# Moving rounded activations from byte 128 to byte 0 modulo 256, and all operands of the peer mix to byte 192

**Profile.** How to read it: one execution, slowest core, us unless ns; L and a number is a source line. 1 busy time by engine, 2 the same in 40 slices (tenths; PEclk the granted TensorE clock), 3 DMA queues, 4 the chain that set the end, 5 groups by cost and what they waited for, 6 DMA issues and landing times. The chain is left out here.

```text
span 3595.8 us, 54182 instructions
## 1 busy us (share of the span) xinstructions
PE 3347.6 (93%) x21481; PEld 3009.1 (84%) x21481; DVE 2520.4 (70%) x3069; ACT 1918.6 (53%) x2116; POOL 106.9 (3%) x56
## 2 busy tenths in 40 slices
PE   5999899899887899999999998997788999999999
PEld 5988899899887688888888878994688999968887
DVE  7766566487754788888888876635654887685554
ACT  3545444263653677677776764633533444554444
POOL 1000000010000011011101100000000000000000
PEclk9999999999997999999999999998899999999999
DMA  7730365458022799999999984540043555305554
GB/s 266 269 129 17 127 243 218 167 183 290 6 101 88 258 369 367 366 363 367 365 367 363 366 312 164 188 169 25 24 164 119 186 182 189 121 1 190 189 191 153
DMA packets 291524, 739.27 MB, mean 206 GB/s; under 512 B 12817, under 2 KB 12818, under 8 KB 285586
## 3 DMA queue, kind: packets, MB, share of 16 engines
q1 hardware_dynamic: 291346, 736.85, 57.6%
HBM read 735.75 MB, written 1.05 MB: 205 GB/s over the span
## 5 line engine op out<-in xcount | busy, mean ns | idle before, releaser
L2233 DVE TENSOR_TENSOR weight_ring_low<-weight_ring,weights_high 128x2048 fp32r<-128x2048 f32 x224 | 508.5, 2311 | 99.5 <-ACT weights_high L2170 98.7
L2170 ACT ACTIVATE weights_high<-weight_ring 128x2048 fp32r<-128x2048 f32 x224 | 415.8, 1908 | 2.2 <-DMA weight_ring<-in_moe_w 2.2
L2098 PE MATMUL psum_all<-weight_ring_low,expert_in_turn_high 128*128 128x512 f32 x896 | 351.3, 392 | 0.0
L3378 PE MATMUL psum_all<-peer_h_high,expert_rows_high 128*128 128x256 f32 x1024 | 286.8, 280 | 5.0 <-DVE expert_rows_low L3426 5.0
L3378 PE MATMUL psum_all<-peer_h_low,expert_rows_high 128*128 128x256 f32 x1024 | 289.6, 283 | 0.0
L3378 PE MATMUL psum_all<-peer_h_high,expert_rows_low 128*128 128x256 f32 x1024 | 286.0, 279 | 0.0
L477 PE MATMUL psum_all<-h_high_projections,high_projections 128*128 128x256 f32 x960 | 272.3, 284 | 12.6 <-DVE h_low_projections L342 10.2
L477 PE MATMUL psum_all<-h_low_projections,high_projections 128*128 128x256 f32 x960 | 273.2, 285 | 0.0
L477 PE MATMUL psum_all<-h_high_projections,weight_ring_low 128*128 128x256 f32 x960 | 269.2, 280 | 0.0
L2233 DVE TENSOR_TENSOR weight_ring_low<-weight_ring,first_weights_high 128x2048 fp32r<-128x2048 f32 x112 | 257.7, 2342 | 2.4 <-issue 2.4
L3400 ACT ACTIVATE expert_rows_high<-expert_rows 128x1024 fp32r<-128x1024 f32 x128 | 135.6, 1061 | 186.0 <-PE psum_all L3378 184.1
(11 more groups left out here) (660 smaller groups left out, 9329.3 us busy)
## 6 DMA issues: line engine op xcount, KB each, us to landing
weight_ring<-in_moe_w SPq DMA_DIRECT2D x336, 1024.0 KB, 5.2
weight_ring<-in_w_in SPq DMA_DIRECT2D x48, 2048.0 KB, 8.6
expert_rows<-in_peer_down SPq DMA_DIRECT2D x128, 512.0 KB, 3.2
expert_rows<-in_peer_up SPq DMA_DIRECT2D x128, 512.0 KB, 3.2
weight_ring<-in_ffn_halves SPq DMA_DIRECT2D x42, 1024.0 KB, 5.9
branch_out<-in_ada_w SPq DMA_DIRECT2D x64, 512.0 KB, 9.8
weight_ring<-in_w_out SPq DMA_DIRECT2D x6, 2048.0 KB, 8.7
weight_ring<-in_ada_w SPq DMA_DIRECT2D x4, 2048.0 KB, 14.0
```

Of the source, the lines that this page charges most:

```text
L2098: mm = pe.matmul(k.ps[:, q, :], x[:, c], w[:, c], start=(c == 0 and n == 0), stop=(c == KC - 1 and n == 2))
L2170: act.activation(high[q][:, h * HALF:(h + 1) * HALF], k.ring[:, q, h * HALF:(h + 1) * HALF], ACT.Copy).then_inc(high_made[q], 1)
L2233: dve.tensor_tensor(k.low[:, q, part], k.ring[:, q, part], high[q][:, part].bitcast(F32), ALU.subtract).then_inc(low_made[q], 1)
L3378: mm = pe.matmul(half(k.ps, 2 * (s % 3)), w, x[:, c], start=(c == 0 and q == 0), stop=(c == KC - 1 and q == 2))
```

**Timings so far.**

| what | before |
|---|---|
| time, median of 3 runs | 3586.8 us (3580.46 to 3599.81) |
| profiled execution | 3597.54 us |
| its span | 3595.8 us |
| TensorE products (PE) | 93% busy, 21481 of them |
| weight loads (PEld) | 84% |
| VectorE (DVE) | 70% |
| ScalarE (ACT) | 53% |
| DMA | 739.27 MB, mean 206 GB/s |
| granted TensorE clock, mean | 0.968 of full speed |
| products 128x128 by 128x256 in projections, feed-forward, branches and first peer pass | 11,904 |
| products 128x128 by 128x512 in the peer mix | 1,536 |

**Task.**

```python
def hybrid_mixer(h, w_in, conv_w, a_log, dt_bias, out_norm, w_up_dn, w_up_sb, w_out):
    proj = h @ w_in
    ...
    y_dn = o.reshape(B, S, DN_V).astype(h.dtype) @ w_up_dn
    ...
    return (g_dn * y_dn + g_sb * y_sb) @ w_out

def swiglu(h, w1, w3, w2):
    return (jax.nn.silu(h @ w1) * (h @ w3)) @ w2

def _peer(hn, w_query, sub_keys, expert_down, expert_up):
    q = (hn @ w_query).reshape(b, s, PEER_HEADS, 2, PEER_QUERY_DIM // 2)
    ...
        u = expert_down[ib]
        act = jax.nn.gelu(jnp.einsum('bld,blhkd->blhk', hb, u), approximate=False)
        coef = (gb * act.astype(F32)).astype(hb.dtype)
        vv = expert_up[ib]
        return jnp.einsum('blhk,blhkd->bld', coef, vv)
```

**Patch.**

`BLOCKS_AT` goes from 128 to 0, so all lined-up blocks, also the results, hidden states and branch outputs, start at phase 0. The high weights of the branches, which lie over the projections, keep phase 64 by a new offset. `peer_h_high` is put at phase 0 with 256 bytes added to stay clear of the rows before it. In the mix, high rows (before at 64) and both coefficient tiles (before at 128) go to the ring's phase 192, at which the low rows are already; a second name, `mix_high`, stands for the rows there.

```diff
-WEIGHTS_AT, BLOCKS_AT, REST_AT = 64, 128, 192
+WEIGHTS_AT, BLOCKS_AT, REST_AT = 64, 0, 192
...
-        high = alias("weights_high", k.proj_at - BLOCKS_AT + WEIGHTS_AT, [P, H, SLOT])
+        high = alias("weights_high", k.proj_at - (BLOCKS_AT - WEIGHTS_AT) % 256, [P, H, SLOT])
...
-        self.h_high = units("peer_h_high", PEER_RAW + PEER_HIGH, 2, F32R, [P, KC, T], (BLOCKS_AT - REST_AT) % 256)
+        self.mix_high = units("expert_rows_mixed", PEER_RAW, PEER_HIGH, F32R)
+        self.h_high = units("peer_h_high", PEER_RAW + PEER_HIGH, 2, F32R, [P, KC, T], (BLOCKS_AT - REST_AT) % 256 + 256)
...
-        self.coef_high = units("peer_coef_high", PEER_RAW + PEER_HIGH, 1, F32R, [P, 4, T], (BLOCKS_AT - REST_AT) % 256)
-        self.coef_low = units("peer_coef_low", PEER_RAW + PEER_HIGH + 1, 1, F32R, [P, 4, T], (BLOCKS_AT - REST_AT) % 256)
+        self.coef_high = units("peer_coef_high", PEER_RAW + PEER_HIGH, 1, F32R, [P, 4, T])
+        self.coef_low = units("peer_coef_low", PEER_RAW + PEER_HIGH + 1, 1, F32R, [P, 4, T])
...
-                    hi, lo = m.high[:, (NK + s) % PEER_HIGH], m.low[:, (NK + s) % PEER_RAW]
+                    hi, lo = m.mix_high[:, (NK + s) % PEER_HIGH], m.low[:, (NK + s) % PEER_RAW]
```

More of the change, by code:

```diff
@@ L3640, in high @@
                     act.wait_ge(k.experts_in[(NK + n) % PEER_RAW], loaded_units(NK + n))
-                    act.activation(m.high[:, (NK + n) % PEER_HIGH], m.raw[:, (NK + n) % PEER_RAW], ACT.Copy).then_inc(high_made, 1)
+                    act.activation(m.mix_high[:, (NK + n) % PEER_HIGH], m.raw[:, (NK + n) % PEER_RAW], ACT.Copy).then_inc(high_made, 1)
                 def coef(n):
@@ L3663, in _ @@
                     dve.wait_ge(high_made, n + 1)
-                    dve.tensor_tensor(m.low[:, (NK + n) % PEER_RAW], m.raw[:, (NK + n) % PEER_RAW], m.high[:, (NK + n) % PEER_HIGH].bitcast(F32),
+                    dve.tensor_tensor(m.low[:, (NK + n) % PEER_RAW], m.raw[:, (NK + n) % PEER_RAW], m.mix_high[:, (NK + n) % PEER_HIGH].bitcast(F32),
                                       ALU.subtract).then_inc(low_made, 1)
```

**Outcome.** New time over old: 0.9899, so faster.

The changed kernel takes 3552.93 us (median of 4 runs, 3550.24 to 3554.92) against 3588.99 us: a ratio of 0.9899, 95% interval 0.9874 to 0.9923, so 36 us less. The profiled executions have spans of 3553.1 and 3595.8 us, 42.7 us apart, more than the medians because that of the kernel before took 8.6 us more than its median and that of the kernel after 2.0 us more than its own. Instructions are the same in number and order. TensorE's busy time falls by 48.9 us (3347.6 to 3298.7) and its idle time rises by 6.2 us, which together make the 42.7 us; VectorE and ScalarE are busy as long as before to within 1 us.

The account below looks back on a forecast made before the run. The prediction took TensorE, busy 93% of the span, as the bound; 18 us from the dense products and 3 us from the mix made about 20 us less, so 3567 us, range 3530 to 3608.

Parts of the forecast that it names:

- What bounds the kernel: Whole kernel: TensorE, busy 93% of the span, bounds it; only the pace of its products can change the time.
- The direction: Whole kernel: about 20 us less; chances 0.42 faster by over 0.5%, 0.38 within 0.5%, 0.20 slower.
- The size of the stall per product: Dense products: starts 119 ns apart in the peer stage against 113 in the second mixer, 6 ns visible stalling each.
- How many products lose it: Dense products: a third of 11,904 gain 6 ns each, 24 us, less a few for stages already fast: 18 us.
- The mix: Peer mix: products at 397 to 390 ns all come to 391, 512 x 6 ns = 3 us gained.
- The case against it: Dense products: mirror image slows both products with rounded high weights, 4,000 more losing 3 to 6 ns; 3605 us; slower 0.20.

**Why the prediction was right on the direction, and short on the size.**

**The main cause.** The kernel became 36 us faster because the dense products of TensorE run at 113 ns from start to start nearly everywhere, where they ran at 119 ns for about three quarters of the time. What decides it is the pair of distances, modulo 256 bytes, between the blocks that TensorE streams and the high and low weights that it holds. With the blocks 64 bytes above the high and 64 below the low weights, as before, a stream of products that begins slow stays slow until it is interrupted: of 39 streams of at least 25 products, 29 were slow from start to end (over 116 ns in the mean of any twelve distances in a row), 10 fast from start to end, and none changed. With the blocks 64 below the high and 64 above the low weights, as after, 24 of 39 streams began slow, and all 39 went over to the fast pace within the first 24 products. The phase of the blocks by itself does not decide. With every operand 64 bytes lower, and so the blocks at 192 instead of 0, the kernel took 3552.8 us; with the blocks at those same addresses and the phases of the high and low weights swapped (128 and 0 instead of 0 and 128), 3589.9 us. With the blocks left at 0 and only the high weights moved from 64 to 192, it took 3594.4 us.

**What bounds the kernel: right.** The prediction put the change's whole effect on the pace of TensorE's products, since no instruction, byte or semaphore changes. TensorE's busy time fell by 48.9 us, that of VectorE and ScalarE by 1 us each.

**The direction: right, but without a reason.** The prediction gave 0.42 to a gain of over 0.5%, and 1.0% came. It knew that the blocks would lie on the other side of the weights, not why that side should be the better one; that it was is in part luck.

**The size of the stall per product: right.** It read 119 against 113 ns off two stretches of the kernel before, 6 ns a product. The mean over slow and fast groups is 118.8 and 113.4 ns, 5.4 ns.

**How many products lose it: the step that failed.** The prediction saw both paces at the same phases and concluded that much of the difference must come from something that the change leaves alone; so it counted a third of the 11,904 products, 24 us less a few. What the change left alone is that many streams begin slow, 29 of 39 before and 24 of 39 after; what it did change is whether a slow beginning lasts. At the distances of before 753 of 975 groups of twelve products in a row were slow (a mean distance over 116 ns), at those of after 36 of 970. That is 753 x 12 x 5.4 ns = 49 us for before and about 2 us for after, 47 us less, twice the 24 us that were counted. In time, the dense stages gave 35 us. Of the difference 5 us went to the clock, by an estimate from the rows: in the profiled execution of the kernel after, 169 dense products fell into stretches in which TensorE was granted half of its full clock (1.2 GHz), in that of before 117, and a product there takes 212 ns from start to start instead of 113. And 6.2 us of the busy time that was saved stand as longer idle time of TensorE, among others 2.4 us of a new wait for the low part of the memory tokens at the head of the second mixer and some 0.3 to 0.9 us each at waits for low weights and the like. A faster stream reaches its waits earlier.

**The mix: right in kind, a little small.** Forecast were 3 us from bringing the three kinds of products from 397, 392 and 390 ns to 391. They came to 389 ns, and the 1,536 products of the mix start over 348.0 us instead of 353.1: 5 us.

**The case against it: not borne out.** The prediction feared that the mirror image would make two of three products slow instead of one. That takes the products one by one, each slowed by its own distance. But in a slow stretch all three are slowed together: in the first peer pass of the kernel before, the distances after the three kinds of products are 117.6, 121.2 and 117.9 ns on average, in the kernel after 113 to 114 ns. And the effects of the two distances don't add: with the blocks 64 above the low weights, it cost 41 us to go from 64 below the high weights to 64 above them (3552.9 and 3594.4 us); with the blocks 64 below the low weights, it cost 15 us (3576.3 and 3591.4 us).

**Other explanations.** The clock was granted in full in slow and fast stretches alike. The pace of 119 ns stood in 10 us in which VectorE and ScalarE did practically nothing and DMA moved nothing, so it isn't a contest with another engine or a transfer. The Trainium skill, page "SBUF — State Buffer", section "🔬 SBUF: two separate sides", says that TensorE and ScalarE wait for no other engine at the SBUF and that transfers and engines don't disturb each other; on transfers the trace agrees (86 products in 10 us with DMA at 0 GB/s, 87 at 159 GB/s). The same page, section "A bandwidth-pool intuition that's wrong (but worth ruling out)", lists a second, independent read port for weight loads. If that means that streamed blocks and weights never hinder one another, this case differs, and the measurement decides: with only the high weights moved from 64 to 192, 895 of 972 groups were slow instead of 36 of 970, and the kernel took 3594.4 instead of 3552.9 us.

**What stays open.** Why the distance above and below should differ, where in TensorE or in the SBUF the 5 to 6 ns arise, and why a stream begins in one pace or the other after an interruption: no run shows it. Distances of 64 bytes to either side are all that was tried in the dense stages; all weights and blocks at one phase was not. In the mix, where all operands lie at one phase, no product is slowed. Whole steps of 256 bytes made no difference where they occur: by the addresses in the changed kernel, the high blocks of the first peer pass lie 192 and the low blocks 448 bytes above the high weights modulo 512, and both kinds of products have a median of 276 ns.

**What to carry to other kernels.**

In a stream of products without waits, compare the median with the minimum of the durations, and the distance from start to start between stretches of the same shape: medians of 279 to 282 ns over a minimum of 275 were worth 1% here. Look at the spread of the times too: 33 us over 25 runs at the old addresses, under 5 us over 8 runs at the new distances. Then move the streamed against the held operand in steps of 64 bytes, keeping the shapes, and go by the times of several runs and by whole traces, not by one stretch, since one and the same set of addresses shows both paces. Where a kernel has two sets of weights, both distances have to be tried together: neither one alone predicted the time.

**What the runs showed of the hardware that was not expected.**

The slow and the fast pace are states that change at interruptions: at the distances of before, none of 39 streams of products changed its pace without one. In one loop of the run with blocks at 192, high weights at 128 and low weights at 0, 532 products fit into one stretch of 60 us and 508 into another, at the same addresses and a full clock. With the distances of after, the slow pace does not last: all streams were fast within 24 products. The fast pace scales with the columns: in the changed kernel 113.4 ns for 256 columns and 348.0 us / 1535 = 226.7 ns for 512. And the distances that are good for products of 256 columns with changing weights were not free in the mix before, where the rows are streamed and the coefficients held: streamed rows 64 below and 64 above the coefficients, 353.1 us / 1535 = 230.0 ns a product, 3 ns over the pace with all at one phase.
